# A hybrid attention and MoE step: other PSUM banks in differential attention, and the last projection tile in plain order

### What does this kernel compute?

```python
z = x @ w_in                                  # 1024 -> 2080 columns, split in c_q, c_kv, k_r, dq, dk, dv
# (A) latent attention, 8 heads
q = rms_norm(c_q) @ w_uq ; kv = rms_norm(c_kv) @ w_ukv ; rope on the 32 decoupled columns
mla_o = softmax(q_nope k_nope^T + q_pe k_pe^T, mask) @ v
# (B) differential attention, 4 heads, two maps each
s = einsum('bqhcd,bkhcd->bchqk', dq, dk) * DIFF_SCALE    # c = 0, 1
p = softmax(where(mask, s, -inf))                        # mask: chunks of 64, block causal
a = p[:, 0] - lam * p[:, 1]
diff_o = rms_norm(einsum('bhqk,bkhe->bqhe', a, v)) * 0.8
# both: output projection, LN, top-2 mixture of 32 experts, LN
```

### What does the change do?

In the projections, the last call with a current tile (t = 8) loses its special order: TensorE's `turn_q(7)` and ScalarE's `qT_copy(7)` go behind the fifth column group, and the sync engine issues `store_early(8)` ahead of `store_late(7)`, as for all other tiles. In the differential part all transposes use bank 4, outputs use bank 6 only, and the freed banks 5 and 7 take the scores of short steps (from its sixth step on; the step with `r == 8` takes banks 0 and 1). The transposes of the second half of the keys come after the values of the step ahead, and the values wait for one more scaled copy.

```diff
-WO_FROM = 6
+WO_FROM, SIX_FROM = 6, STEPS_M + 5
...
-        self.o_bank = 6 + self.p
+        self.o_bank = 6 if self.diff else 6 + self.p
 
     def bank(self, m, c):
 
         if self.big:
             return 2 * m + c
+        if self.diff and self.r == 8:
+            return m
+        if self.n >= SIX_FROM:
+            return (5, 7)[m]
         return m if Step(self.n - 1).big else 2 + m
...
     def late(self, m, half):
 
-        return m == 1 and self.big
+        return half == 1 if self.diff else m == 1 and self.big
 
     def turn_bank(self, m, half):
-        if self.big:
-            return 4 + half
-        return 4 + m if not self.diff else 4 if self.last else 5
+        if self.diff:
+            return 4
+        return 4 + half if self.big else 4 + m
...
@@ sync engine, body1
-                if isinstance(t, int) and t == NT:
-                    store_late(t - 1, 1 - p)
-                    store_early(t, p)
-                    return
                 if is_tile(t, NT):
                     store_early(t, p)
                 if is_tile(t - 1, NT):
...
@@ TensorE, body1
-                early = isinstance(t, int) and t == NT
-                if early:
-                    turn_q(t - 1, q)
                 if cur:
                     z_of(t, p, 4)
-                if prev and not early:
+                if prev:
                     turn_q(t - 1, q)
...
@@ TensorE, scores
                 need(pe, S["exp_done"], SCORES_BEFORE[a.n])
+                if a.n == SIX_FROM:
+                    pe.wait_ge(S["om_done"], STEPS_M)
+                    pe.wait_ge(S["pT_hi"], turned(STEPS_M - 1)[1])
...
@@ TensorE, values
-                if a.n - 2 < STEPS_M:
+                if a.n <= STEPS_M:
                     need(pe, S["om_done"], a.n - 1)
                 else:
-                    pe.wait_ge(S["od_done"], a.n - 1 - STEPS_M)
+                    pe.wait_ge(S["od_done"], a.n - STEPS_M)
...
@@ ScalarE, body1
-                early = isinstance(t, int) and t == NT
-                if early:
-                    qT_copy(t - 1, q)
                 if cur:
                     keep(t, p, 4)
-                if prev and not early:
+                if prev:
                     qT_copy(t - 1, q)
```

### What did one profiled run look like?

One profiled execution on the slowest core, in us unless ns is written; L12 is line 12 of the kernel. 1 busy time (PEld: TensorE's weight loads), 2 busy tenths in 40 slices (PEclk: granted clock), 3 DMA queues, 4 the chain that ended last, 5 costly groups with the idle time before them and its releaser, 6 DMA issues. The chain is left out here.

```text
span 1269.4 us, 16663 instructions
## 1 busy us (share of the span) xinstructions
PE 1127.1 (89%) x5833; PEld 759.5 (60%) x5833; DVE 493.5 (39%) x1134; ACT 345.1 (27%) x837; POOL 262.9 (21%) x363
## 2 busy tenths in 40 slices
PE   5799999999599999888869999549999999999955
PEld 4588888888356666666648787424444444444422
DVE  2522222222145555566645778731122112212138
ACT  2312222222134444466662221101111111111112
POOL 0100000000015642333323333321111111111113
PEclk9899999999889999999989889759999999999977
DMA  8612222222557031152020111356999999899455
GB/s 266 214 40 85 85 85 84 84 77 80 142 147 247 23 80 62 47 165 61 14 73 34 67 67 59 119 178 207 344 341 343 341 320 314 308 319 311 149 225 205
DMA packets 166385, 203.44 MB, mean 160 GB/s; under 512 B 34928, under 2 KB 135920, under 8 KB 166320
## 3 DMA queue, kind: packets, MB, share of 16 engines
q1 hardware_dynamic: 156528, 184.71, 44.6%
q0 software_dynamic: 9792, 17.88, 3.8%
HBM read 172.25 MB, written 46.02 MB: 172 GB/s over the span
## 5 line engine op out<-in xcount | busy, mean ns | idle before, releaser
L1015 PE MATMUL ps<-wgu,hgT 128*128 128x512 f32 x512 | 227.5, 598 | 1.5 <-DVE hgT L1682 1.5
L1015 PEld LDWEIGHTS ps<-wgu,hgT 128*128 128x128 f32 x512 | 95.7, 192 | 110.6 <-issue 110.6
L719 PE MATMUL ps<-w_in_sb,xT 128*128 128x512 f32 (+2 forms) x360 | 134.1, 372 | 9.5 <-DVE w_in_rest L1424 9.5
L1495 DVE TENSOR_REDUCE nmax<-ps 128x1 f32<-128x1024 f32 (+5 forms) x144 | 98.1, 723 | 99.7 <-PE ps L856 91.4
L719 PE MATMUL ps<-w_in_sb,xTl 128*128 128x512 f32 (+2 forms) x360 | 128.8, 358 | 0.0
L719 PE MATMUL ps<-w_in_rest,xT 128*128 128x512 f32 (+2 forms) x360 | 127.8, 355 | 0.0
L840 PE MATMUL ps<-hk,hq 64*128 64x512 f32 (+4 forms) x416 | 87.3, 522 | 40.1 <-ACT pr L1199 27.5
L1033 PE MATMUL ps<-wdn,hidT 128*128 128x512 f32 x256 | 115.3, 593 | 1.1 <-DVE hidT L1694 1.1
L1199 ACT ACTIVATE pr<-ps,nmax 128x1024 f32<-128x1024 f32 (+5 forms) x144 | 101.7, 712 | 29.8 <-DVE nmax L1495 28.7
L1827 POOL TENSOR_TENSOR rsum<-psums,const 128x2 f32<-128x2 f32 (+1 forms) x72 | 56.5, 785 | 229.1 <-ACT pr L1199 229.0
L1688 DVE TENSOR_TENSOR hid<-sil,ps 128x256 f32<-128x256 f32 x32 | 13.5, 422 | 206.6 <-ACT sil L1316 206.6
(11 more groups left out here) (192 smaller groups left out, 1820.4 us busy)
## 6 DMA issues: line engine op xcount, KB each, us to landing
wgu<-in_w_exp_gate SPq DMA_DIRECT2D x32, 1024.0 KB, 7.8
wgu<-in_w_exp_up SPq DMA_DIRECT2D x32, 1024.0 KB, 10.5
wdn<-in_w_exp_down SPq DMA_DIRECT2D x32, 1024.0 KB, 14.1
yy<-pair_d SPq DMA_DIRECT2D x8, 1024.0 KB, 12.1
w_in_raw<-in_w_in SPq DMA_DIRECT2D x3, 2048.0 KB, 10.4
x_in<-in_x_prompt SPq DMA_DIRECT2D x8, 512.0 KB, 3.3
w_raw<-in_w_out SPq DMA_DIRECT2D x1, 4096.0 KB, 13.3
xr<-in_x_prompt SPq DMA_DIRECT2D x8, 512.0 KB, 3.5
```

What stands on the lines that cost most here:

```text
L719: mm = pe.matmul(ps[:, bank, 0:n], x[p][:, k, :].bitcast(F32R), w[:, k, c0:c0 + n].bitcast(F32R), start=k == 0 and i == 0, stop=k == KD - ...
L1015: mm = pe.matmul(ps[:, p, :], hgT[p][:, k, :], wgu[w][:, k, :], start=k == 0, stop=k == KD - 1)
L1495: v.tensor_reduce(nmax[a.p][0:R, m:m + 1], sc, AX.X, ALU.max, negate=True).then_inc(S["max_done"], 1)
```

### What were the times without the change?

| | |
|---|---|
| median of three runs | 1271.22 us (1267.94 to 1274.95) |
| the profiled execution | 1271.22 us, its span 1269.4 us, granted TensorE clock 0.945 |
| TensorE busy | 1127.1 us (89%) |
| VectorE busy | 493.5 us (39%) |
| ScalarE busy | 345.1 us (27%) |
| GpSimd busy | 262.9 us (21%) |
| TensorE busy, 300 to 330 / 330 to 345 / 345 to 360 us | 27.33 / 7.03 / 7.84 us |
| TensorE, VectorE, ScalarE busy, 600 to 620 us | 16.71 / 12.15 / 11.38 us |

### What happened to the run time?

Change in run time: +1.6%.

The changed kernel took 1290.35 us (median of 4 runs, 1288.44 to 1294.62) against 1270.51 us for the kernel before (median of 4): a ratio of 1.0157, 95% interval 1.0118 to 1.0196. It is about 20 us slower, beyond the range of the prediction (1269 to 1288). The profiled execution shown here took 1294.53 us, its span was 1292.6 us at a mean granted clock of 0.938 (before: 1269.4 us, 0.945).

A forecast was written before the change was run, and what follows sets the result against it. Bounds: TensorE's last projection, stores and first loads between projections and attention; TensorE's scores waiting for the previous step's exponentials in differential attention. Sum: 1271.2 + 7.5 (late loads) + 0.5 (differential attention), about 1279 us, range 1269 to 1288.

The forecast's parts named there:

- the differential attention: Stage after the latent part: score waits removed by new banks, against new waits on copy and transposes; counted at +0.5 us.
- The late stores of the last full projection tile: Between projections and attention: tile 7's six late stores delay the first loads and tile 8's expansions; +7.5 us to the end.
- The single output bank: Differential attention: values wait for ScalarE's scaled copy; from a gain of 0.1 us to a loss of up to 0.4.
- The shared transposes' bank: Differential attention: transposes sharing one bank add waits as well; no size of its own, within the stage's +0.5 us.
- What was to be won: Differential attention: new score banks remove TensorE's waits on the exponentials, 17.8 us in all, the most that could be won.
- strongest other way: Earlier scores let ScalarE and VectorE run ahead; half of 17.8 us won cancels late loads: 1270 us; no own chance given.

### Why was the prediction wrong?

The prediction had 1279 us, +7.5 us for the later stores and loads and +0.5 us for the differential attention. Slower was right, the size wasn't: it took 1290.35 us.

- **The late stores of the last full projection tile.** It said that six stores ahead of the first attention load put off everything behind by their issue and landing. Right in mechanism, a little too large: issue took 3.6 us (325.32 to 328.95) and landing 3.7, the two near the 7.5 predicted, but the stores ahead of them went out 1.8 us earlier, where the prediction had under 1 us given back. The first attention load went out 5.5 us later and the first scores started 6.1 us later (355.18 against 349.05). With the old order put back, the changed kernel took 1285.32 instead of 1290.35 us; the intervals of the two ratios to before overlap, so the size in time isn't settled.

- **The single output bank.** It said that the values would wait for the scaled copy, at a cost near zero. Right: with that bank alone the kernel took 1271.19 us against 1268.76, and a unit of nine steps 32.23 us against 31.66. The changed kernel's waits on that copy (9.2 us) look like the cause, but fall to a sixth over the same stretch (6.3 to 1.0 us) once the exponentials are on time.

- **The shared transposes' bank.** This is the step that failed: it "adds waits as well", the prediction said, and put no number of its own to them; the whole stage was counted at +0.5 us and took 17.1 us more in the profiles. The prediction followed the banks from one engine to the next and took the exponentials' start as unchanged. It didn't follow the SBUF buffer of the probabilities, of which there are two, used in turn. ScalarE's exponentials overwrite what TensorE's transposes of two steps back still have to read. Before, a long step's transposes went to two banks in one go and were done before the exponentials were due. Now the second half must wait until ScalarE has copied the first out of the one bank (0.60 us), and comes behind the values, so the exponentials of four of nine steps start late: with 768 keys, 3.70 us after the start of their scores' matmuls instead of 2.84. The exponentials stand in the chain scores, maxima, exponentials, scaled copy, values, next scores, so a unit of nine steps grew from 31.66 to 34.96 us.

**The main cause of the measured outcome** is this hold: ScalarE's exponentials wait until TensorE's late transposes have read the buffer that they overwrite. The kernel before with the transposes' edit alone (one bank, second half behind the values) took 1289.56 us against 1268.76 (1.7%), as much as the whole change. One more buffer of probabilities, with banks and order left as changed, brought the unit back to 31.88 us, the differential part from 135.2 to 121.1 us (118.1 before) and the time from 1290.35 to 1279.56 us. The shared bank alone cost 17 us (1285.32), the late place alone 8.6 us (1276.91 against 1268.34).

- **What was to be won.** The prediction took TensorE's waits of the scores on the exponentials, 17.8 us in all, as the most that could be won, and its strongest other way had half of them won. They did go, from 17.8 to 5.0 us. But these scores were of short steps, and the values behind them wait for a scaled copy that ScalarE makes behind the exponentials: part of the wait moved from the scores to the values. Even with the hold removed, the freed banks leave a unit at 31.88 us, no better than 31.66: from 545 to 650 us the scores' waits fell from 16.8 to 3.1 us, but TensorE's transposes now wait 6.1 us for the mixed probabilities and for the copy, where it was 0.7 us.

- **TensorE's clock** took a share that the prediction didn't have. In the kernel before it was granted in full from 550 to 650 us. In the changed kernel it was full from 550 us until about 634 us and then fell to half, the level of 1.2 GHz. Windows of the changed kernel (busy time and count of TensorE, its weight loads, VectorE, ScalarE and GpSimd, then granted clock, DMA share and GB/s), and TensorE's eight score matmuls at the same place of two units:

```profile
560.00:564.00 4.00, 2.21 (x19) 1.76 (x17) 1.96 (x4) 2.30 (x6) 0.74 (x3) 1.00 0.00 0
630.00:634.00 4.00, 2.21 (x19) 1.70 (x17) 1.96 (x4) 2.30 (x6) 0.74 (x3) 1.00 0.01 2
634.00:638.00 4.00, 4.00 (x21) 2.73 (x18) 1.49 (x2) 0.55 (x3) 0.58 (x3) 0.60 0.02 4
```

```profile
598.61 1.99 PE L840 MATMUL ps<-hk,hq 64*128 64x512 f32 x8 [1.68 <-ACT pr L1196]
...
633.58 2.65 PE L840 MATMUL ps<-hk,hq 64*128 64x512 f32 x8 [1.68 <-ACT pr L1196]
```

Ahead of the drop TensorE was busy 2.21 of 4 us and waited 1.68 us, and its eight score matmuls then took 2.65 us. The same wait stands in the two units before (563.64 and 598.61), there with the clock at 1.00 throughout and 1.99 us for the eight. So this gap alone doesn't explain the drop. The Trainium skill (TensorE: Matmul & The Clock Gate, section "What's actually happening") says that the gate goes by how busy the array has been, and knows two levels, 1.2 and 2.4 GHz; the trace agrees on the levels, 0.50 from 635 to 638 us and 1.00 at 640. The unit with this drop took 35.75 us at a mean of 0.95, the one without 34.96. The end of the part, behind the last of these units, took 36.8 us at 0.87 where it took 29.2 us at 1.00: TensorE was busy 29.80 us for the same 189 matmuls instead of 24.91. With the shared bank alone in the kernel before it took 32.2 us at 1.00, so some 3 of the 7.6 us would be the hold and the rest the clock; that split is an estimate. With the extra buffer the clock there was 0.95 and the time 31.5 us, so most of the drop went with the hold, but why it comes where it does stays open.

By the medians, of the extra 20 us the buffer's run gives back 9 to 11 and the old order's 4 to 5; the single output bank cost 2.4 us where it was run alone. The 2 to 4 us that are left stay unassigned: single edits need not add up, and the runs of one kernel lie several us apart.

### What carries over to other kernels?

When a change shares a PSUM bank or moves an operation back in TensorE's order, list every buffer that this operation reads, and ask which engine waits to overwrite it: the cost may come through an SBUF buffer that the change doesn't touch. A new wait in the profile can be an echo of another; the one to believe is that whose removal brings the time back, here a 512-column buffer. Waits that vanish from one engine's list are no gain while the same result is needed one instruction later.

### What did the runs show of the hardware?

The clock's drop wasn't expected in a stage in which TensorE is busy 80% of the time. It also isn't read off the last gap: in the changed kernel a wait of 1.68 us at the same place of three units, each behind the same work, was followed by a full clock twice and by 0.60 over 4 us once. In the kernel before, where the longest wait at that place was 1.34 us, the clock stayed full until the end of the differential part. What the lower clock costs is in the same rows: eight score matmuls took 2.65 instead of 1.99 us.
